# Middle block: engine orders rearranged and the first weight split moved into its end; cross attention: two cached key tiles per prompt unit

## The chip, the cores and the metric

The kernel runs on one core of one Trainium2 chip, as one launch. The metric is device time in microseconds (us) of that core, from a few timed runs of the whole launch; beside them stands one execution taken by the hardware profiler, from which every row below is read.

## The reference

One decoder layer for two groups of sequences that share the weights: a prompt of 1024 positions, and 8 sample sequences of 4 new positions each (32 rows). All is float32, D_MODEL is 1024.

```python
def parallel_mixer(xn, ...):            # sub-layer 1
    z = xn @ w_in                       # -> q, k, v (12 heads of 64), u (256 SSM channels)
    ...                                 # dilated attention in 3 head groups; a sample row
                                        # reads its keys and values from a cache
    alpha = softmax(stack(lses, 2), 2)  # over the triple of groups
    attn = stack(outs, 2) * alpha
    y, h_re, h_im = s5_scan(u, s0_re, s0_im, p)
    zs = gelu(y); ssm_out = zs * sigmoid(zs @ w_glu + b_glu)
    return concatenate([rmsnorm(attn), rmsnorm(ssm_out)]) @ w_out
def cross_attention(hn, mkv, p):        # sub-layer 2: 4 heads of 256, 256 memory tokens
    q = rmsnorm(hn @ w_xq) / 16
    pr = softmax(q @ k.T)               # prompt: k, v from mem_prompt; sample: cache_mem_kv
    return (pr @ v) @ w_xo
def conv_ffn(hn, ...):                  # sub-layer 3
    up = hn @ w_up; c = conv3(up)
    return (silu(gate) * val) @ w_down
```

## The kernel before, in words

The stages follow each other with a barrier between: projection (`block_project`), middle block (`block_middle`: state-space part, sample attention over the cache, gates, norms, and the transposition of the mixer's output into `XH`/`XL`), a dense stage (`block_dense`, "moq": w_out, memory keys and values, w_xq), cross attention (`block_cross`), a dense stage for w_xo ("x"), and the feed-forward part. Inside a stage each engine has its own list of instructions, written out by hand in a function of its own, and runs it strictly in that order; semaphores order the engines against each other. Nothing is scheduled by a program.

A weight matrix multiplication is split in three: each operand is kept as a high part (ScalarE, ACT, copies it to a rounded format: `WH`, `XH`) and the rest (VectorE, DVE, subtracts: `WL`, `XL`). A weight block of 256 columns is loaded to `wstage`, split on ACT (`WH`, L1723) and DVE (`WL`, L1795), and TensorE (PE) starts on a block when its `WL` is there. The first block of "moq" (w_out) is loaded to `wstage` at the end of the middle block and split after the barrier.

In the middle block the sample attention goes by 28 pairs of cached key tiles: PE transposes a pair (L1327), ACT copies it out (`take_keys`, L915), PE multiplies it with the queries (L1338, weights are the keys, the moving operand has 2 to 8 columns). `keys(first, last)` runs some of the pairs; the state-space work stands between. On ACT `squares(g)` (L926) squares the attention output of head group g, once DVE's `sum_squares(g-1)` (L1149) has read the buffer before. DVE rescans the states in two halves (L1168 to L1188), and `sum_squares(1)` comes behind both. PE's `tz_p` products (L1419) need both halves' first readings (`l_r`). In the last part PE, for each of 9 row tiles, makes a gate product (L1505), DVE adds a bias and multiplies, `scale(a)` (L1263) scales one of 24 attention pieces which GpSimd (POOL, L903) then multiplies with the gains; ACT squares the gated rows for their norm (L1019), takes roots (L1022), copies the sample attention's output from two banks (`oS`, L1036). Then `take_head` (ACT, L1029) and `take_rest` (DVE, L1297) split 33 transposed pieces (L1540) into `XH` and `XL`, over four banks in rotation.

In cross attention a prompt unit is one row tile with one head (32 units): PE scores (L2032), DVE maximum, ACT exponential (L1969), DVE normalisation, PE transposition (L2041), PE weighing with the values (L2052), ACT and DVE take the output. One cached key tile of the samples goes along with each unit: transposition (L2063, from the ring of 6 loads), ACT copy (L1976), product with 4 query columns (L2073). When all 32 units are through, the sample scores are transposed, go through the softmax as a 33rd unit, and PE multiplies the 32 cached value tiles (L2105, 4 columns each) one after another; then comes the barrier.

Of the kernel before, what the change touches and what calls it, by code (L numbers as in the profile page):

```python
# [654 lines left out]
def block_middle(nc, I, O, S):  # L655
# [40 lines left out]
    with ExitStack() as c:  # L696
# [33 lines left out]
        w3 = sb("w3", [P, A])  # L730
# [27 lines left out]
        w_sub, w_ex, w_ms, w_rt = sem("w_sub"), sem("w_ex"), sem("w_ms"), sem("w_rt")  # L758
# [150 lines left out]
        def _(act):  # L909
# [55 lines left out]
            take_keys(16, 22)  # L965
# [6 lines left out]
            act.wait_ge(w_sub, 1)  # L972
            nc.scalar.activation(w1[:], w1[:], ACT.Exp).then_inc(w_ex, 1)
# [7 lines left out]
            for g in range(G):  # L981
# [7 lines left out]
            act.wait_ge(w_ms, 1)  # L989
            nc.scalar.activation(w3[:], w3[:], ACT.Sqrt).then_inc(w_rt, 1)  # L990
# [3 lines left out]
                .then_inc(pt_c, 1)  # L994
            act.wait_ge(y_ok, 4)
# [7 lines left out]
            for j in range(TILES + 2):  # L1003
# [8 lines left out]
                if j >= 2:  # L1012
# [18 lines left out]
            act.wait_ge(v_p, UNITS)  # L1031
            for g in range(G):
                for hp in range(2):
                    for hh in range(2):
                        ps = slice(64 * hh, 64 * hh + 64)
                        ins = nc.scalar.activation(oS[ps, 2 * g + hp],  # L1036
                                                   bank[hp][ps, 64 * g + TS * hh:64 * g + TS * hh + TS], ACT.Copy)
                ins.then_inc(o_c, 1)
# [11 lines left out]
            for k in range(8, len(work)):  # L1050
                take_head(k)

        @blk.vector
        def _(dve):
# [8 lines left out]
            x = [sm[:, k] for k in range(24)]  # L1063
            dve.wait_ge(ld_lam, S["n_lam"])
# [12 lines left out]
            nc.vector.memset(Qbd[:], 0.0).then_inc(q_zero, 1)  # L1077
            dve.wait_ge(q_zero, 1)
            for hh in range(2):
                ps = slice(64 * hh, 64 * hh + 64)  # L1080
                nc.vector.tensor_copy(Qbd[ps, :, :, hh], qkS[ps, :, 0]).then_inc(q_bd, 1)
# [127 lines left out]
            dve.wait_ge(st_r, n_stat)  # L1209
            lse = [al[:, :, g, 0] for g in range(G)]  # L1210
            link(nc.vector.tensor_tensor(w2[:], lse[0], lse[1], ALU.max))
            link(nc.vector.tensor_tensor(w2[:], w2[:], lse[2], ALU.max))
            for g in range(G):
                ins = nc.vector.tensor_tensor(w1[:, :, g], lse[g], w2[:], ALU.subtract)
            ins.then_inc(w_sub, 1)
# [9 lines left out]
            dve.wait_ge(w_ex, 1)  # L1225
            link(nc.vector.tensor_tensor(w2[:], w1[:, :, 0], w1[:, :, 1], ALU.add))
            link(nc.vector.tensor_tensor(w2[:], w2[:], w1[:, :, 2], ALU.add))
            link(nc.vector.reciprocal(w2[:], w2[:]))
            for g in range(G):
                link(nc.vector.tensor_tensor(w1[:, :, g], w1[:, :, g], w2[:], ALU.mult))  # L1230
# [4 lines left out]
            for g in range(G):  # L1235
                link(nc.vector.tensor_tensor(al[:, :, g, 0], w1[:, :, g], w1[:, :, g], ALU.mult))
                link(nc.vector.tensor_tensor(al[:, :, g, 1], al[:, :, g, 1], al[:, :, g, 0], ALU.mult))
# [10 lines left out]
            nc.vector.tensor_tensor(ysb[0:TS, NT], ysb[0:TS, NT], glS[:], ALU.add).then_inc(ysm_ok, 1)  # L1248
            link(nc.vector.tensor_tensor(w2[:], al[:, :, 0, 1], al[:, :, 1, 1], ALU.add))
# [4 lines left out]
            link(nc.vector.reciprocal(w3[:], w3[:]))  # L1254
# [13 lines left out]
            for j in range(TILES + 2):  # L1268
# [9 lines left out]
                scale(6 + j, 7 + j)  # L1278
            scale(17, A)
# [29 lines left out]
            for k in range(10, len(work)):  # L1309
                take_rest(k)  # L1310
# [243 lines left out]
def block_dense(nc, I, O, S, stages):  # L1554
# [41 lines left out]
    with ExitStack() as c:  # L1596
# [35 lines left out]

        def split_before(s):
# [7 lines left out]
        def _(sp):  # L1641
# [4 lines left out]
            def load_weights(b):  # L1646
                sp.wait_ge(w_lo, b)
                st, j = blocks[b]
                sp.dma_start(wstage[:], weight_block(I, weights[st], j)).then_inc(w_ld, 16)
# [50 lines left out]
        def _(act):  # L1700
# [15 lines left out]
            def split_weights(b):  # L1716
                if b:
                    act.wait_ge(w_ld, 16 * b)
                else:
                    act.wait_ge(S["w_next"], 16 if has_m else 32)  # L1720
# [36 lines left out]
            split_weights(0)  # L1757
# [32 lines left out]
        def _(dve):  # L1790
            link = linker(dve, c_dve)

            def split_weights(b):
                dve.wait_ge(w_hi, b + 1)
# [26 lines left out]
            split_weights(0)  # L1821
# [31 lines left out]
        def _(pe):  # L1853
# [58 lines left out]
def block_cross(nc, I, O, S):  # L1912
# [3 lines left out]
    ring, kTx, sTx, Pm, PT = S["cross_over"]  # L1916
    bank = S["bank"]
    SC, TRB, OO, TRK = bank[0:2], bank[2:4], bank[4:6], bank[6]
    NU = NT * X + 1
    RING = 6  # L1920
    loads = [(kv, b, h) for kv in range(2) for b in range(DB) for h in range(X)]
    NL = DB * X
    with ExitStack() as c:
# [3 lines left out]
        st = c.enter_context(nc.sbuf_tensor("st6", [P, 4, NU], F32))  # L1927
        r_ld = [sem(f"r_ld{i}") for i in range(RING)]
        sp_, mx, ex, pn = sem("s"), sem("mx"), sem("ex"), sem("pn")
        tp, tc, op, oh, ol = sem("tp"), sem("tc"), sem("op"), sem("oh"), sem("ol")  # L1930
        kp, kc, ks, vp = sem("kp"), sem("kc"), sem("ks"), sem("vp")
        sc_ = sem("sc")
        c_dve = sem("c_dve")
        blk = c.enter_context(nc.Block())

        def out_place(Xt, u):
            if u == NU - 1:
                return Xt[:, :, SEQ:T]
# [3 lines left out]
        def out_bank(u):  # L1942
            if u == NU - 1:
                return OO[u % 2][:, 0:8 * TS].rearrange("p (k n) -> p k n", k=8)
            return OO[u % 2][:, 0:2 * P].rearrange("p (k n) -> p k n", k=2)

# [13 lines left out]
        def _(act):  # L1960
# [4 lines left out]
            def exps(u):  # L1965
                act.wait_ge(mx, u + 1)
                if u >= 2:
                    act.wait_ge(tp, u - 1)
                nc.scalar.activation(Pm[:, u % 2], SC[u % 2][:, 0:2 * P], ACT.Exp, bias=st[:, 1, u:u + 1],  # L1969
                                     scale=1.0 / 16, accum_out=st[:, 2, u:u + 1]).then_inc(ex, 1)  # L1970

            def take_keys(j):
                act.wait_ge(kp, j + 1)
# [5 lines left out]
            for u in range(NU - 1):  # L1979
                take_keys(u)  # L1980
                exps(u)
                if u >= 2:
                    take_output(u - 2)
            act.wait_ge(ks, NL)
            nc.scalar.activation(sTx[:], bank[7][:, 0:2 * P], ACT.Copy).then_inc(sc_, 1)
            exps(NU - 1)
            for u in range(NU - 3, NU):
                take_output(u)

        @blk.vector  # L1990
        def _(dve):
            link = linker(dve, c_dve)

            def maxima(u):
                dve.wait_ge(sp_, u + 1)
                link(nc.vector.tensor_reduce(st[:, 0, u:u + 1], SC[u % 2][:, 0:2 * P], AX.X, ALU.max, negate=True))
# [655 lines left out]
```

## Time and profile before

| | |
|---|---|
| median of 3 timed runs | 2151.79 us (2150.81 to 2152.84) |
| the profiled execution: its own time | 2154.55 us |
| its span, first to last instruction | 2152.9 us |
| PE busy (matmul) | 1995.6 us, 93% of the span |
| PE weight loads busy | 1856.9 us, 86% |
| DVE, ACT, POOL busy | 965.4 us (45%), 671.2 us (31%), 244.8 us (11%) |
| mean granted clock of PE | 0.896 of full speed |

The profile's own time is the span and 1.65 us around it, and stands 2.76 us above the median of the timed runs. "Busy" counts overlapped stretches of an engine once. The granted clock is the share of PE's full 2.4 GHz that it was given; 0.50 is 1.2 GHz. A float32 matmul stands in the trace as two records and a float32 transposition as one.

### The profile page before, as it was taken

The numbers are of one execution on the slowest core, as the hardware profiler recorded it, in microseconds if no ns is written. First come the engines' busy times: TensorE is split into PE (matmuls) and PEld (weight loads), VectorE is DVE, ScalarE is ACT, GpSimd is POOL, SyncE is SP. The second block draws the span as 40 slices with busy tenths as digits, with TensorE's granted clock in tenths as the row PEclk, the third lists the DMA queues.
The fourth block names the chain that finished last, engine by engine and source line by source line (L and its number), as shares of the span: only waits on it lengthen the run. The fifth ranks groups of instructions, "written<-read, shape, count | busy, mean of one in ns | idle before, by whom it ended". The sixth has DMA issues, their size and how long they took to land. (4 is left out here: it accounts for less than half of the span.)

```text
span 2152.9 us, 32099 instructions
## 1 busy us (share of the span) xinstructions
PE 1995.6 (93%) x12704; PEld 1856.9 (86%) x12704; DVE 965.4 (45%) x2020; ACT 671.2 (31%) x1575; POOL 244.8 (11%) x561
## 2 busy tenths in 40 slices
PE   5899999976999599899899898999999999999997
PEld 4798999866789499899899897989988998899886
DVE  5614445447021643644352126355455545554554
ACT  5324333322131532544342104322322232223221
POOL 2502505125100100000000000000000000000000
PEclk9999999955555699999997698999999999999998
DMA  4211100012213242220323310221211121112102
GB/s 139 62 38 43 45 17 21 7 58 89 41 51 106 74 159 69 69 89 1 93 79 104 107 40 20 62 59 32 60 30 58 32 60 30 57 32 60 30 21 82
DMA packets 135728, 125.24 MB, mean 58 GB/s; under 512 B 15284, under 2 KB 128080, under 8 KB 135602
## 3 DMA queue, kind: packets, MB, share of 16 engines
q1 hardware_dynamic: 129986, 109.28, 16.6%
q0 software_dynamic: 5632, 14.44, 2.1%
q8 instruction: 76, 1.25, 0.2%
q14 instruction: 34, 0.28, 0.0%
HBM read 112.43 MB, written 10.60 MB: 57 GB/s over the span
## 5 line engine op out<-in xcount | busy, mean ns | idle before, releaser
L2419 PE MATMUL bank<-XH,WH 128*128 128x352 f32 x1056 | 343.7, 326 | 0.0
L2419 PE MATMUL bank<-XL,WH 128*128 128x352 f32 x1056 | 339.6, 322 | 0.0
L2419 PE MATMUL bank<-XH,WL 128*128 128x352 f32 x1056 | 339.4, 321 | 0.0
L1899 PE MATMUL bank<-WH,XH 128*128 128x256 f32 (+1 forms) x864 | 250.7, 290 | 22.5 <-DVE WL L1795 22.5
L1899 PE MATMUL bank<-WL,XH 128*128 128x256 f32 (+1 forms) x864 | 246.8, 286 | 0.0
L1899 PE MATMUL bank<-WH,XL 128*128 128x256 f32 (+1 forms) x864 | 245.4, 284 | 0.0
L627 PE MATMUL bank<-WH,XH 128*128 128x256 f32 (+3 forms) x648 | 211.5, 326 | 7.7 <-DVE WL L433 7.7
L2350 DVE TENSOR_TENSOR hres<-hres,bank 128x512 f32<-128x512 f32 (+1 forms) x198 | 135.7, 685 | 176.4 <-PE bank L2443 176.2
L627 PE MATMUL bank<-WL,XH 128*128 128x256 f32 (+3 forms) x648 | 203.9, 315 | 0.0
L627 PE MATMUL bank<-WH,XL 128*128 128x256 f32 (+3 forms) x648 | 202.6, 313 | 0.0
L2419 PEld LDWEIGHTS bank<-XH,WH 128*128 128x128 f32 x1056 | 199.2, 189 | 1.2
L2419 PEld LDWEIGHTS bank<-XL,WH 128*128 128x128 f32 x1056 | 199.4, 189 | 0.4
L2419 PEld LDWEIGHTS bank<-XH,WL 128*128 128x128 f32 x1056 | 198.8, 188 | 0.0
L1899 PEld LDWEIGHTS bank<-WH,XH 128*128 128x128 f32 (+1 forms) x864 | 158.7, 184 | 24.3 <-DVE WL L1795 23.5
L2443 PE MATMUL bank<-DH,AH 128*128 128x512 f32 (+1 forms) x396 | 158.9, 401 | 4.6 <-DVE co L2341 4.6
L1899 PEld LDWEIGHTS bank<-WH,XL 128*128 128x128 f32 (+1 forms) x864 | 159.1, 184 | 0.7
L1899 PEld LDWEIGHTS bank<-WL,XH 128*128 128x128 f32 (+1 forms) x864 | 158.4, 183 | 0.6
L2443 PE MATMUL bank<-DH,AL 128*128 128x512 f32 (+1 forms) x396 | 156.7, 396 | 0.0
L2443 PE MATMUL bank<-DL,AH 128*128 128x512 f32 (+1 forms) x396 | 156.6, 395 | 0.0
L627 PEld LDWEIGHTS bank<-WH,XH 128*128 128x128 f32 (+1 forms) x648 | 138.5, 214 | 11.3 <-issue 8.7
L627 PEld LDWEIGHTS bank<-WH,XL 128*128 128x128 f32 (+1 forms) x648 | 138.7, 214 | 1.9
L627 PEld LDWEIGHTS bank<-WL,XH 128*128 128x128 f32 (+1 forms) x648 | 138.6, 214 | 1.7
(440 smaller groups left out, 3433.8 us busy)
## 6 DMA issues: line engine op xcount, KB each, us to landing
wstage<-w_up SPq DMA_DIRECT2D x44, 512.0 KB, 5.1
ring<-cache_mem_kv SPq DMA_DIRECT2D x64, 256.0 KB, 2.9
dstage<-w_down POOLq DMA_DIRECT2D x22, 512.0 KB
wstage<-w_in SPq DMA_DIRECT2D x10, 1024.0 KB, 5.0
ringS<-cache_kv_dil SPq DMA_DIRECT2D x16, 512.0 KB, 6.9
wstage<-w_xkv SPq DMA_DIRECT2D x8, 1024.0 KB, 5.4
ringS<-cache_kv_dil SPq DMA_DIRECT2D x48, 128.0 KB, 2.7
xin<-x_prompt SPq DMA_DIRECT2D x8, 512.0 KB, 3.5
```

The costliest lines, as they stand in the source:

```text
L627: ins = nc.tensor.matmul(out, x, w[:, :, k] if pair else w[:, load % 2, k], start=k == 0 and j == 0, stop=k == KT - 1 and j == 2)
L1899: ins = nc.tensor.matmul(MM[s % 3][:r, 0:WB], x[:, k, cols], w[:, b % 2, k], start=k == 0 and i == 0, stop=k == KT - 1 and i == 2)
L2350: nc.vector.tensor_tensor(dst, dst, bank[6 + u % 2][:rows(t)], ALU.add).then_inc(y, 1)
L2419: ins = nc.tensor.matmul(bank[3 * g + j][:, 0:CH], w[:, slot, k, P * g:P * g + P], x[:, k, CH * j:CH * j + CH], start=k == 0 and i == 0, s ...
L2443: ins = nc.tensor.matmul(bank[6 + u % 2][:r, :], x[:, s, P * t:P * t + r], w[:, s, 512 * half:512 * half + 512], start=s == 0 and i == 0, ...
```

## The change

In the middle block: the clearing and filling of `Qbd` go to the head of DVE's list. On ACT the order of key pairs and squares changes. The weights of the triple (`w1`, `w2`, `w3`) are computed later on both engines, behind the sample softmax and the last `take_y`, and their root is taken by Ln and Exp with one Newton step in place of Sqrt and a reciprocal. ACT's squares of the gated rows go into the gate loop two tiles behind, and `oS` is copied ahead of the roots. DVE's `scale` does two pieces per tile from the seventh on. ACT and DVE split the first w_out block between `take_head(21)` and `(22)`, and `take_rest(22)` and `(23)`; "moq" starts without its own first split.

In cross attention two key tiles go with each unit, from the third on (`KEYS`, `LEAD`), the sample scores take the place of unit 19 (`AT`), and the 128 products with cached values are spread over the units from 22 on (`FIRST`), two at a time, into a bank of their own. The ring has 10 slots, not 6.

```diff
@@ block_middle, ACT
-            take_keys(8, 10)
+            take_keys(8, 16)
             squares(1)
-            take_keys(10, 13)
-            squares(2)
-            take_keys(13, 16)
             for q in range(4):
                 act.wait_ge(tz_p, q + 1)
...
-            take_keys(16, 22)
+            take_keys(16, 19)
+            squares(2)
+            take_keys(19, 22)
...
-            for j in range(TILES):
-                n = rows(j)
-                act.wait_ge(so, j + 1)
-                nc.scalar.activation(gate(j)[:n], ysb[:n, j], ACT.Square, accum_out=nrm[:n, 0, j:j + 1])\
-                    .then_inc(so_q, 1)
+                if j >= 4:
+                    i = j - 4
+                    n = rows(i)
+                    act.wait_ge(so, i + 1)
+                    nc.scalar.activation(gate(i)[:n], ysb[:n, i], ACT.Square, accum_out=nrm[:n, 0, i:i + 1])\
+                        .then_inc(so_q, 1)
...
-            for k in range(8, len(work)):
+            for k in range(8, 22):
+                take_head(k)
+            act.wait_ge(S["w_next"], 16)
+            nc.scalar.activation(S["WH"][:, 0], S["wstage"][:], ACT.Copy).then_inc(S["w_first_hi"], 1)
+            for k in range(22, len(work)):
                 take_head(k)
@@ block_middle, DVE
-                scale(6 + j, 7 + j)
-            scale(17, A)
+                scale(min(A, 6 + 2 * j), min(A, 8 + 2 * j))
@@ block_dense, PE
                 if s == 0 or steps[s - 1][3] != b:
-                    pe.wait_ge(w_lo, b + 1)
+                    if b == 0 and has_m:
+                        pe.wait_ge(S["w_first"], 1)
+                    else:
+                        pe.wait_ge(w_lo, b + 1 - done_before)
@@ block_cross, PE
+            for v in range(NV + 2):
+                keys(KEYS * (v - LEAD))
+                if v == AT - 1:
+                    sample_scores(KEYS * (v - LEAD) - 1)
+                if v < NV:
+                    scores(v)
+                if v < AT - 1:
+                    sample_scores(KEYS * (v - LEAD) - 1)
+                keys(KEYS * (v - LEAD) + 1)
+                if 0 < v <= NV:
+                    transpose_p(v - 1)
+                if v >= FIRST:
+                    sample_values(2)
+                sample_scores(KEYS * (v - LEAD))
+                if prompt(v - 2) is not None:
+                    weigh(prompt(v - 2), v >= FIRST)
+            sample_values(4 * NL)
```

ACT's list in the middle block, before: the rows from the copies of `WBR`/`WBI` to the second group of six key pairs. `kTcS` is the copied key pair, `sq` the squares, `R` the four `tz` copies.

```order
362 L953 ACTIVATE WBR<-bank 128x512 x2
363 L953 ACTIVATE WBI<-bank 128x512 x2
364 L915 ACTIVATE kTcS<-bank 128x512 x2
365 L926 ACTIVATE sq<-att 128x2048
366 L915 ACTIVATE kTcS<-bank 128x512 x3
367 L926 ACTIVATE sq<-att 128x2048
368 L915 ACTIVATE kTcS<-bank 128x512 x3
369 L963 ACTIVATE R<-bank 16x4x128 x4
370 L915 ACTIVATE kTcS<-bank 128x512 x6
```

The same place of ACT's list in the changed kernel.

```order
362 L953 ACTIVATE WBR<-bank 128x512 x2
363 L953 ACTIVATE WBI<-bank 128x512 x2
364 L915 ACTIVATE kTcS<-bank 128x512 x8
365 L926 ACTIVATE sq<-att 128x2048
366 L960 ACTIVATE R<-bank 16x4x128 x4
367 L915 ACTIVATE kTcS<-bank 128x512 x3
368 L926 ACTIVATE sq<-att 128x2048
369 L915 ACTIVATE kTcS<-bank 128x512 x3
```

The second and third squares have moved behind key pair 15 and key pair 18.

PE's list in cross attention, before: one unit in the middle of the stage. `ring` is a cached key tile, `kTx` its copy, `PT` the transposed probabilities.

```order
4592 L2032 MATMUL bank<-kmT,qxT 128x256 x2
4593 L2073 MATMUL bank<-qxT,kTx 128x4 x4
4594 L2041 MATMUL bank<-ident,Pm 128x128 x2
4595 L2052 MATMUL bank<-PT,Vm 128x128 x4
4596 L2063 MATMUL bank<-ident,ring 128x128 x4
```

The same in the changed kernel: a unit of the part with keys.

```order
4608 L2123 MATMUL bank<-ident,ring 128x128 x4
4609 L2082 MATMUL bank<-kmT,qxT 128x256 x2
4610 L2135 MATMUL bank<-qxT,kTx 128x4 x4
4611 L2123 MATMUL bank<-ident,ring 128x128 x4
4612 L2096 MATMUL bank<-ident,Pm 128x128 x2
4613 L2135 MATMUL bank<-qxT,kTx 128x4 x4
4614 L2107 MATMUL bank<-PT,Vm 128x128 x4
```

And a unit of the changed kernel's part with cached values (`PTs` are the samples' transposed probabilities), which before stood as 128 products behind the last unit.

```order
4670 L2082 MATMUL bank<-kmT,qxT 128x256
4671 L2096 MATMUL bank<-ident,Pm 128x128 x2
4672 L2152 MATMUL bank<-PTs,ring 128x4 x2
4673 L2107 MATMUL bank<-PT,Vm 128x128
4674 L2152 MATMUL bank<-PTs,ring 128x4 x2
4675 L2107 MATMUL bank<-PT,Vm 128x128
4676 L2152 MATMUL bank<-PTs,ring 128x4 x2
4677 L2107 MATMUL bank<-PT,Vm 128x128
4678 L2152 MATMUL bank<-PTs,ring 128x4 x2
4679 L2107 MATMUL bank<-PT,Vm 128x128
4680 L2152 MATMUL bank<-PTs,ring 128x4 x2
4681 L2082 MATMUL bank<-kmT,qxT 128x256
```

Each unit has gained a second tile's four transpositions and four products in the first part, and twelve products of 4 columns in the second.

## Rows read from the trace of the kernel before

**Rows 1.** Busy time by stretch: middle block, cross attention (us, busy, clock, DMA)

```profile
466.80:738.00 271.20, 234.10 (x1208) 200.19 (x1208) 111.88 (x259) 81.31 (x179) 68.00 (x96) 0.54 0.24 68
1041.50:1211.80 170.30, 161.77 (x1092) 157.45 (x1092) 60.74 (x197) 50.38 (x132) 0.00 (x0) 0.81 0.34 106
```

**Rows 2.** Waits of PE, 420 to 760 us (total, times, longest)

```profile
PE bank L1338 <- ACT kTcS L915: 17.5, 2, 16.2
...
PE bank L1548 <- ACT oS L1036: 10.4, 1, 10.4
PE bank L1899 <- DVE WL L1795: 8.8, 1, 8.8
PE bank L1365 <- DVE Qbd L1081: 3.6, 1, 3.6
```

**Rows 3.** ACT in order of time, 506 to 543 us (start, us)

```profile
535.78 1.91 ACT L926 ACTIVATE sq<-att 128x2048 f32<-128x2048 f32 x1 [15.68 <-DVE st L1149]
```

**Rows 4.** DVE in order of time, the same stretch

```profile
525.01 0.68 DVE L1171 TENSOR_TENSOR R<-EI,bank 128x512 f32<-128x512 f32 x1
...
533.47 2.28 DVE L1149 TENSOR_REDUCE st<-sq 128x32 f32<-128x2048 f32 x1
```

**Rows 5.** PE in order of time, the same stretch

```profile
516.24 0.66 PE L1327 MATMUL bank<-ident,ringS 128*128 128x128 f32 x4
...
517.55 0.63 PE L1327 MATMUL bank<-ident,ringS 128*128 128x128 f32 x4
...
539.95 1.09 PE L1327 MATMUL bank<-ident,ringS 128*128 128x128 f32 x4
...
542.47 0.60 PE L1419 MATMUL bank<-CAR,BpR 64*16 64x128 f32 x2
```

**Rows 6.** Single lines: ns min/median/max, first and last start in us

```profile
L1419 PE MATMUL bank<-CAI,BpI x32: 414/416/418, 542.9 to 555.0; 64*16 64x128 f32 x32
L1514 PE MATMUL bank<-ident,ysb x18: 289/421/454, 653.7 to 697.1; 128*128 128x128 f32 x16, 32*128 32x32 f32 x2
L997 ACT ACTIVATE ysb<-ysb x1: 1910/1910/1910, 636.9 to 636.9; 128x2048 f32<-128x2048 f32 x1
```

**Rows 7.** DVE and ACT in order of time, 703 to 719 us

```profile
707.00 6.45 DVE L1263 TENSOR_TENSOR att<-att,w 128x256 f32<-128x256 f32 x8
...
714.90 3.64 DVE L1289 SCALAR_TENSOR_TENSOR ysb<-ysb,nrm,gain_bc 128x256 f32<-128x256 f32 x9
```

```profile
708.91 1.28 ACT L1022 ACT_TABLE_LOAD   x1
714.15 0.21 ACT L1022 ACTIVATE nrm<-nrm 128x8 f32<-128x8 f32 x1 [3.96 <-DVE nrm L1282]
...
714.35 2.42 ACT L1036 ACTIVATE oS<-bank 64x32 f32<-64x32 f32 x12
```

**Rows 8.** ACT, DVE and PE in order of time, 736 to 747 us

```profile
740.05 1.28 ACT L1714 ACT_TABLE_LOAD   x1 [2.59 <-PEq L2583]
741.34 1.91 ACT L1723 ACTIVATE WH<-wstage 128x2048 fp32r<-128x2048 f32 x1
```

```profile
743.28 2.29 DVE L1795 TENSOR_TENSOR WL<-wstage,WH 128x2048 fp32r<-128x2048 f32 x1 [4.90 <-ACT WH L1723]
```

```profile
745.63 0.58 PE L1899 MATMUL bank<-WH,XH 128*128 128x256 f32 x1 [8.83 <-DVE WL L1795]
```

**Rows 9.** Busy time by stretch in cross attention: 90 us of units, the cached values

```profile
1060.00:1150.00 90.00, 90.00 (x719) 87.12 (x718) 51.42 (x166) 42.69 (x110) 0.00 (x0) 1.00 0.26 80
1157.40:1211.80 54.40, 54.38 (x256) 54.30 (x256) 0.29 (x1) 0.00 (x0) 0.00 (x0) 0.50 0.41 126
```

**Rows 10.** Single lines of PE and ACT in cross attention

```profile
L2063 PE MATMUL bank<-ident,ring x128: 272/273/474, 1047.9 to 1148.5; 128*128 128x128 f32 x128
```

```profile
L1976 ACT ACTIVATE kTx<-bank 128x512 f32<-128x512 f32 x28 | 16.7, 597 | 1.5
```

```profile
L2032 PE MATMUL bank<-kmT,qxT 128*128 128x256 f32 x112 | 28.8, 380 | 0.0
```

More of the change, by code:

```diff
@@ L1002, in _ @@
                                      ACT.Copy).then_inc(f_s, 1)
-            for j in range(TILES + 2):
+            for j in range(TILES + 4):
                 if j < TILES:
@@ L1063, in _ @@
             x = [sm[:, k] for k in range(24)]
+            nc.vector.memset(Qbd[:], 0.0).then_inc(q_zero, 1)
+            dve.wait_ge(q_zero, 1)
+            for hh in range(2):
+                ps = slice(64 * hh, 64 * hh + 64)
+                nc.vector.tensor_copy(Qbd[ps, :, :, hh], qkS[ps, :, 0]).then_inc(q_bd, 1)
             dve.wait_ge(ld_lam, S["n_lam"])
@@ L1308, in _ @@
                                            ALU.mult, ALU.mult).then_inc(as_n, 1)
-            for k in range(10, len(work)):
+            for k in range(10, 23):
+                take_rest(k)
+            dve.wait_ge(S["w_first_hi"], 1)
+            nc.vector.tensor_tensor(S["WL"][:, 0], S["wstage"][:], S["WH"][:, 0].bitcast(F32), ALU.subtract)\
+                .then_inc(S["w_first"], 1)
+            for k in range(23, len(work)):
                 take_rest(k)
@@ L1977, in take_keys @@
                     .then_inc(kc, 1)
[L1979 to L1988, printed above, removed]
+            for v in range(NV + 3):
+                if prompt(v - 3) is not None:
+                    take_output(prompt(v - 3))
+                take_keys(KEYS * (v - LEAD))
+                if v == AT - 1:
+                    act.wait_ge(ks, NL)
+                    nc.scalar.activation(sTx[:], SB[:, 0:2 * P], ACT.Copy).then_inc(sc_, 1)
+                if v < NV:
+                    exps(v)
+                take_keys(KEYS * (v - LEAD) + 1)
+            act.wait_ge(vp, NL)
+            nc.scalar.activation(XH[:, :, SEQ:T], sample_out, ACT.Copy).then_inc(soh, 1)
         @blk.vector
@@ L2025, in _ @@
+            dve.wait_ge(soh, 1)
+            nc.vector.tensor_tensor(XL[:, :, SEQ:T], sample_out, XH[:, :, SEQ:T].bitcast(F32), ALU.subtract)\
+                .then_inc(ol, 1)
         @blk.tensor
         def _(pe):
[L2027 to L2034 removed]
@@ L2036, in transpose_p, with scores @@
-            def transpose_p(u):
-                pe.wait_ge(pn, u + 1)
-                if u >= 2:
-                    pe.wait_ge(tc, u - 1)
+            def scores(v):
+                if v >= 2:
+                    pe.wait_ge(ex, v - 1)
+                u = prompt(v)
+                if u is None:
+                    pe.wait_ge(sc_, 1)
+                    for m in range(2):
+                        ins = nc.tensor.transpose(SC[v % 2][:, P * m:P * m + P], sTx[:, P * m:P * m + P], ident[:])
+                else:
+                    i, h = u // X, u % X
+                    for e in range(2):
+                        ins = nc.tensor.matmul(SC[v % 2][:, 0:2 * P], qxT[:, 2 * h + e, P * i:P * i + P],
+                                               kmT[:, 2 * h + e], start=e == 0, stop=e == 1)
+                        if e == 0 and v >= FIRST:
+                            sample_values(2)
+                ins.then_inc(sp_, 1)
@@ L2092, in _ @@
[L2092 to L2108 removed]
+            next_value = 0
@@ new lines, in sample_values @@
+            def sample_values(n):
+                nonlocal next_value
+                for i in range(next_value, min(4 * NL, next_value + n)):
+                    j, e, m = i // 4, i // 2 % 2, i % 2
+                    _, b, h = loads[NL + j]
+                    if i == 0:
+                        pe.wait_ge(tcs, 1)
+                    if i % 4 == 0:
+                        pe.wait_ge(r_ld[(NL + j) % RING], 16 * ((NL + j) // RING + 1))
+                    col = TS * (2 * h + e) + DT * b
+                    ins = nc.tensor.matmul(SB[:, col:col + DT], ring[:, (NL + j) % RING, m, P * e:P * e + P],
+                                           PTs[:, m, TS * h + DT * b:TS * h + DT * b + DT],
+                                           start=m == 0, stop=m == 1)
+                    if i % 4 == 3:
+                        ins.then_inc(vp, 1)
+                    next_value = i + 1
```

241 lines of the change are left out of this document (120 added, 121 removed).

## The prediction, made before the changed kernel ran

> **What bounds the kernel now.** I read the page first (PE 93% busy, clock 0.896), then busy time by stretch, the waits of PE, the order of time around each wait, and single lines for counts. In the two stages that the change touches PE is busy for most of the time, so what counts is its idle stretches and its clock: the middle block takes 271.2 us at 0.54 and cross attention 170.3 us at 0.81 [rows 1]. In the middle block PE's idle time is few and large: 16.2 us in which a key product waits for ACT's copy, 10.4 us for the copies of `oS`, 8.8 us for the first weight split behind the barrier, 3.6 us for `Qbd` [rows 2]. In cross attention the units run at 1.00 with PE busy for 90.00 of 90 us, but the 256 records of the cached values run at 0.50 and take 54.4 us [rows 9].
>
> **Middle block, start.** `Qbd` is filled before DVE waits for anything, so the 3.6 us [rows 2] go. What comes next, the small transpositions, needs DMAs of which the trace shows no wait; I take the whole 3.6, with 0 as the lower bound.
>
> **The 16.2 us.** On ACT `squares(2)` stands with three key pairs behind it in the queue, and ACT idles 15.68 us before it, until 535.78 [rows 3]: it needs `sum_squares(1)`, which DVE starts at 533.47 behind both scan halves [rows 4]. PE is stuck behind ACT's queue. In the new order six pairs (10 to 15) go through. PE reaches them at 516.24 [rows 5] less 3.6, 512.6. A pair costs 1.31 us (517.55 less 516.24) at the higher clock and 2.52 at the lower (542.47 less 539.95) [rows 5]. I take the higher, since these pairs follow the same wide products that had raised the clock before: 7.9 us, to 520.5. Then `tz_p`, which now must not wait for DVE: its second half needs DVE's reading done, 525.01 and 0.68 us [rows 4], less 3.6, so 522.1; the first half keeps PE until 526.8. It took 12.5 us (542.5 to 555.0) [rows 5, 6], so it ends at 533.0 in place of 555.0: a gain of 22.0 with the 3.6 in it. With pairs at the lower clock it is 7.3 less, 14.7; that is the lower bound. `squares(2)` is met three pairs later, about 540.5, when `sum_squares(1)` is done (535.75 less 3.6), so it costs ACT 1.91 us against a pair's 2.52 on PE: nothing.
>
> **Triple weights later.** ACT and DVE now do them ahead of the gelu. The gelu started at 636.9, and PE first needs it at 653.7; with its own 1.91 us [rows 6] 14.9 us are free. The chain that is put before it is about 20 DVE operations on 288 columns or fewer, and on ACT two table loads and three small operations. By the nearest rows, 0.40 us for DVE on 256 columns (3.64 for 9) and 1.28 for a load [rows 7], that is at most 8 + 2.6 + 1.2, 11.8 us, below 14.9. Cost nothing; what went beyond would be paid one for one.
>
> **Norm and oS.** Before, DVE did eight `scale` until 713.45 (707.00 and 6.45), so the root came at 714.15, DVE's nine norm products ended at 718.54, and only then `take_rest` could free banks [rows 7]. Now no `scale` is left when DVE reaches 707.00, the last gated row is ready there, and of ACT's nine squares, which went on until the load at 708.91 [rows 7], one is left (I put 0.4, as DVE's for that size). Then ACT copies `oS` (2.42) and loads the table (1.28): root at 711.1. PE's wait for `oS` shrinks from 10.4 to about 3.4 us, but the stall moves: PE waits again for banks until the norm products (3.64 us) are through. So the gain is 714.15 less 711.1, 3.0 us, not 7.
>
> **The split.** Before, PE starts "moq" at 745.63; ACT's first instruction behind the barrier is at 740.05 [rows 8]. I let PE start there: 5.5 us. In the middle block the split stands in the take_head/take_rest pipeline, where four banks give little slack: 1.91 on ACT and 2.29 on DVE [rows 8], less 0.4 caught up, 3.8 us. Net 1.7; bounds 5.5 (all hidden) and 1.3 (none). The next block's load also no longer waits for this split.
> Sum of the middle block: 22.0 + 3.0 + 1.7 = 26.7 us.
>
> **Cross attention.** Nothing is removed but time at 0.50. In 90 us at 1.00 PE did 719 records, of which 112 are the 256-column scores [rows 9, 10], which I count double: 90 / (719 + 112) = 0.108 us per record. The cached values cost 54.4 / 256 = 0.2125 us each at 0.50, twice that: a record with 4 columns costs as much as one with 128. At 1.00 they would take 256 x 0.108 = 27.7 us: 26.7 gained. `LEAD` lets PE do two units' scores and one transposition while the first key tile is on its way; it arrives at 1047.9 [rows 10], so this is 10 records, 18 counted, worth 1.9 us. The pauses around the sample softmax I leave as they are: they now fall on the three light units 19 to 21. One more copy on ACT and DVE ends the stage, 0.8 us (twice DVE's 0.40). Sum 26.7 + 1.9 - 0.8 = 27.8 us. ACT gets 0.60 us per unit more [rows 10], on 1.54 (42.69 busy in 27.8 units of 30 counted records [rows 9]), while the unit grows from 3.24 to 42 x 0.108 = 4.5 us: no bound. The DMA share of 0.26 [rows 9] grows to 0.37: no bound either.
>
> Sum 26.7 + 27.8 = 54.5: 2154.55 less 54.5 is 2100.1 for the profiled execution. That stood 2.76 above the median of the runs, so I forecast 2097 for the median.
>
> **The clock.** All of the gain in cross attention hangs on 1.00 holding while the values are mixed in. The rows show both ends. With 8 of 26 records of a unit narrow (4 columns) it held for 90 us; with all narrow it fell and stayed down, though PE was busy for 54.38 of 54.40 us [rows 9]. The changed kernel has 16 of 38 narrow with keys and 24 of 38 in the value part: between. "TensorE: Matmul & The Clock Gate" of the Trainium skill (Part 1, The HAM clock gate, and HAM oscillation) says that the clock falls when PE goes idle and that a PE kept busy keeps 2.4 GHz. By that rule the values would have run at 1.00 before and the mixing would gain nothing of the 26.7; the row with 0.50 at full busy time contradicts it, and the measurement decides. The sum above uses only the row.
>
> **Rivals.**
> (1) The clock falls inside the value part (128 products at 12 per unit, 10.7 units of 4.5 us, 48 us in all) and stays down. From where it falls each us costs one more: 0 to 48 us lost, 2097 to 2145, middle 2121. For it: 24 of 38 is nearer to all than to 8 of 26. Against: wide records stand between every four narrow ones. 0.28.
> (2) A new wait takes back part of the middle block's 26.7: the pairs at the lower clock (7.3), a key load not there yet, or POOL late with the scaled pieces. 2103 to 2113. 0.08.
> (3) Slower: the clock is low when cross attention starts (0.50 behind the barrier) and the new mix does not raise it. The whole stage is 104 us of units (32 x 30 counted records) and 27.7 of values at 1.00, 132 in all, and at 0.50 takes 132 more: 2097 + 132, less about 3 that the start costs anyway, 2226. Against: before it rose at once, and keys, scores and weighing stand side by side for 20 counted records. It decides when 55 us of work run at the low clock: the value part and 1.5 units before it. 0.04.
> (4) The change does nothing, since stalls reappear elsewhere at full size: the 16.2 could only do so if `tz_p` waited for DVE, against [rows 4]. 0.01.
>
> **Numbers.** 0.59 for the forecast with its own range 2088 to 2108; 0.28, 0.08, 0.04, 0.01 for the rivals. The range goes to 2086 below (split hidden, +3.8; a stage start with more luck of the clock) and to 2138 above, which leaves out the last fifth of rival 1 and rival 3. Faster by over 0.2% (4 us, about what a measurement of this kernel can tell) 0.95; within 0.01; slower 0.04.
>
> **What would show it.** PE's waits: the 16.2 and 3.6 gone, the one for `oS` near 3 and a new one of about 4 at L1540's successor, the 8.8 near 3. `tz_p` ending about 533. Cross attention about 142 us with 1.00 from its first 10 us to the end. Wrong would be: 0.50 inside the value part, or a wait of over 2 us for a ring load.

## The result and the profile after

Five timed runs of the changed kernel gave a median of 2140.50 us (2133.65 to 2143.64), five of the kernel before 2150.81 us (2147.90 to 2152.84). The ratio is 0.9951, with a 95% interval from 0.9937 to 0.9965: 10.3 us faster. The prediction was 2097, its range 2086 to 2138; the result lies 2.5 us above the range.

The profiled execution of the changed kernel took 2143.64 us by its own time, with a span of 2142.1 us, against 2154.55 and 2152.9 before. So spans differ by 10.8 us, and the trace has the whole difference. PE was busy for 2014.0 us in place of 1995.6, with as many instructions (12704), and the mean granted clock went down from 0.896 to 0.892.

The first view is busy time by stretch of the profile after; the columns are those of [rows 1]: from and to, length, then PE, PE's weight loads, DVE, ACT and POOL busy with counts, the granted clock, the DMA share and GB/s. The two rows answer to [rows 1]: the middle block from its first small transpositions to the last head, and cross attention.

```profile
466.70:721.30 254.60, 235.81 (x1208) 200.75 (x1208) 111.01 (x263) 85.08 (x182) 68.00 (x96) 0.53 0.26 73
1020.20:1201.60 181.40, 177.99 (x1092) 168.88 (x1092) 57.19 (x196) 50.02 (x131) 0.00 (x0) 0.76 0.33 99
```

The middle block has become 16.6 us shorter. Cross attention, with the same 1092 records, has become 11.1 us longer, and its clock has gone from 0.81 to 0.76. Read by parts it answers to [rows 9]: the part with two key tiles a unit, the first 9.6 us with values mixed in, and the rest of the value part.

```profile
1046.00:1106.00 60.00, 59.44 (x491) 57.68 (x489) 23.68 (x81) 27.78 (x67) 0.00 (x0) 1.00 0.38 107
1109.70:1119.30 9.60, 9.31 (x77) 8.74 (x76) 4.35 (x16) 2.47 (x8) 0.00 (x0) 1.00 0.39 119
1119.30:1197.80 78.50, 78.50 (x335) 74.39 (x334) 15.83 (x54) 8.16 (x26) 0.00 (x0) 0.50 0.20 60
```

A record is narrow here when 4 columns move. The units with 16 narrow records in 38 held 1.00 throughout. The units with 24 in 38 ran at 1.00 for 9.6 us, in which PE was busy for 9.31, and then at 0.50 for 78.5 us, in which PE was busy for 78.50 us: the clock did not fall for want of work. At 1.00 these 78.5 us would be 39. Before, 54.4 us ran at 0.50 [rows 9], and they held values only. Now units that used to run at 1.00 run at 0.50 as well.

Waits of PE in the middle block of the profile after (total, times, longest), against [rows 2]:

```profile
PE bank L1553 <- DVE XL L1305: 7.1, 4, 4.2
PE bank L1340 <- DMA ringS<-cache_kv_dil: 4.4, 2, 3.4
PE bank L1561 <- ACT oS L1028: 4.1, 1, 4.1
PE bank L1922 <- PEq L2651: 3.2, 1, 3.2
```

The 16.2 and the 3.6 us are gone, the wait for `oS` has gone from 10.4 to 4.1, the one at the stage start from 8.8 to 3.2. Two have come in their place: 4.2 us for DVE's `XL` in the heads, where the longest such wait was 1.2, and 3.4 us for a key load (`ringS`). The latter ends at 485.2 us, 12 us behind the place where PE had waited for `Qbd` (473.2).

```profile
PE bank L1540 <- DVE XL L1297: 2.4, 4, 1.2
```

Two single lines of the profile after give the places in time (ns min/median/max, first and last start in us). The `tz_p` products answer to [rows 6]; the last of them starts at 539.0 in place of 555.0. The first scores of cross attention stood at 1048.8 us before and stand at 1020.8, but they now run ahead of the first key tile; that tile's transposition starts at 1026.6 in place of 1047.9, 21.3 us earlier.

```profile
L1432 PE MATMUL bank<-CAI,BpI x32: 414/416/417, 526.9 to 539.0; 64*16 64x128 f32 x32
L2082 PE MATMUL bank<-kmT,qxT x128: 379/382/774, 1020.8 to 1192.7; 128*128 128x256 f32 x128
```

### The profile page after: what moved, and what is told of

The parts are those of the page before. It is cut to its first block and busy times, and to the rows that moved or that the text cites. A ratio compares the mean times of both kernels' runs of the same rounds, so it can differ in the third digit from the quotient of the medians.

```text
span 2142.1 us, 32101 instructions
## 1 busy us (share of the span) xinstructions
PE 2014.0 (94%) x12704; PEld 1870.2 (87%) x12704; DVE 959.0 (45%) x2023; ACT 673.5 (31%) x1577; POOL 246.0 (11%) x561
```

## Experiments

Twelve kernels ran, each in five rounds against the kernel before, whose median was 2149.67, 2149.04 and 2149.56 us in the three groups (1 to 4, 5 to 8, 9 to 12). Each group ran on a chip of its own.

**1 and 2: each half of the change alone.** No edit of single lines: number 1 has the middle block, the moved split and everything else of the changed kernel, with `block_cross` and its buffers from before; number 2 is the reverse.

> The changed kernel's middle block, with its moved first weight split, ahead of the old cross attention. Theory (the parts add up, and the loss is all in cross attention): in the profile after, the key reads of cross attention begin at 1026.6 in place of 1047.9 us, so this kernel is 21.3 us ahead of before and keeps that: 2150.8 less 21.3 is 2129.5 us. Rival (the middle block's gain is paid back later by itself, and the new cross attention costs nothing): about the 2140.5 us of the full change. By my prediction's sum, 26.7, it would be 2124.

Measured: 2123.96 us (2120.69 to 2127.69), ratio 0.9878 [0.9864, 0.9892].

> The changed kernel's cross attention behind the old middle block. Theory (the clock falls in the value part and makes the stage slower than it was): cross attention takes 175.0 us in the profile after (1026.6 to 1201.6) against 163.9 before (1047.9 to 1211.8), so 2150.8 plus 11.1 is 2162 us, between 2150 and 2166 as the clock falls later or earlier. Rival (the stage gains its 27.8 us as predicted and something else lost it): 2123 us.

Measured: 2162.28 us (2149.17 to 2165.21), ratio 1.0044 [1.0026, 1.0062].

The middle block gains 25.7 us, and the new cross attention loses 12.6; together that is 13.1 against 10.3 for the full change, no more apart than its runs, which spread over 10 us. Nearly all of the missing gain lies in cross attention. Number 2's eight runs spread further, from 2149.17 to 2165.21; the two shortest have the highest mean granted clock (0.898 and 0.899, the others 0.893 to 0.895), so how much of the stage runs at 0.50 differs from one execution to the next. My expectation of 21.3 us for the first came from one profile; the prediction's 26.7 was nearer.

**3: the values behind the last unit again.** Two key tiles a unit stay.

```diff
-    FIRST = AT + 3
+    FIRST = NV + 9
```

> The changed kernel with all products on cached values behind the last unit, as before the change; two key tiles a unit stay. Theory (mixing the values into the units brings the clock down for the units too): the units run at 1.00 to their end and only the 256 value records run at 0.50, for 54.4 us. At 1.00 throughout the stage would be 175.0 less half of the 78.5 us from 1119.3 to 1197.8, about 136; with the values at 0.50 26.7 more, about 163: 12 us less than the full change, 2128 us. Rival (the clock falls when the key part ends, values or not): the same time as the full change, 2140 us, with 0.50 from about 1115 us on.

Measured: 2123.57 us (2121.82 to 2126.63), ratio 0.9878 [0.9863, 0.9892]: 16.9 us below the full change. Busy time by stretch in this kernel, the units without keys and then the values:

```profile
1100.00:1130.00 30.00, 28.72 (x190) 24.22 (x190) 23.70 (x83) 12.64 (x41) 0.00 (x0) 1.00 0.00 1
1134.30:1182.50 48.20, 48.20 (x227) 48.12 (x226) 0.00 (x0) 0.00 (x0) 0.00 (x0) 0.50 0.37 114
```

The units hold 1.00 though DVE and ACT are busier around them and PE is idle for 1.3 of 30 us. It is the mixing of the values, at this rate, that brings them down. And the time is that of number 1: two key tiles a unit, `LEAD` and `AT` by themselves are worth 0.4 us, which is within the noise.

**4: more work.** A product of 256 columns that nobody reads, in three of the six places of a unit.

```diff
+            def pad():
+                nc.tensor.matmul(TRK[:, 0:2 * P], qxT[:, 0, 0:P], kmT[:, 0], start=True, stop=True)
...
                         if e == 0 and v >= FIRST:
                             sample_values(2)
+                            pad()
...
                         if spread:
                             sample_values(2)
+                            if m == 0:
+                                pad()
```

> The changed kernel with 37 more products of 256 columns among the value products, whose results go to the bank that the key part has left and are never read. They are 74 records of about 0.21 us at 1.00, 16 us of work more. Theory (the share of narrow records brings the clock down): with the filler the clock holds at 1.00 to the end, 39 us come back and 16 are paid: 2140.5 less 23 is 2117 us. If it holds for a part of the way, up to 2140. Rival (the clock falls for another reason, such as the time that PE has been busy): the filler runs at 0.50 as well and costs 32 us: 2172 us.

Measured: 2116.32 us (2112.72 to 2117.39), ratio 0.9837 [0.9825, 0.9850]. With 74 records more the kernel is 24.2 us faster. Its value part by busy time:

```profile
1110.00:1170.00 60.00, 60.00 (x444) 56.92 (x445) 17.60 (x60) 9.50 (x30) 0.00 (x0) 1.00 0.33 95
```

60 us at 1.00 with the same narrow records, more weight loads and more time of full busy: none of these three brings the clock down by itself. What changed is how many wide records stand among the narrow ones: 24 of 44 records in a unit are narrow here, in place of 24 of 38, and still in the same runs of four.

**5 and 6: wide value products.** The operands change roles. A tile's probabilities, 4 columns, stand in a zeroed block of 32 columns (`PTw`) and are the weights; the 256 columns of the cached values move. Heads go to PSUM partitions 0, 32, 64 and 96, batches add up in place, and at the end the [128, 256] result is copied and transposed twice. Number 5 mixes one such product into each of the six places, number 6 has all 64 behind the last unit. Both have a ring of 6.

```diff
-                    ins = nc.tensor.matmul(SB[:, col:col + DT], ring[:, (NL + j) % RING, m, P * e:P * e + P],
-                                           PTs[:, m, TS * h + DT * b:TS * h + DT * b + DT],
-                                           start=m == 0, stop=m == 1)
+                    ins = nc.tensor.matmul(SB[TS * h:TS * h + TS, 0:2 * P], PTw[:, m, h, TS * b:TS * b + TS],
+                                           ring[:, (NL + j) % RING, m], start=b == 0 and m == 0, stop=b == DB - 1 and m == 1)
```

> The changed kernel with the roles of the value product's operands exchanged: the probabilities of one batch and head, 32 columns of which 4 are not zero, are loaded as weights, and the 256 columns of the cached values move. 64 products of 256 columns take the place of 128 of 4, with as many records (128 instead of 256) counted double, so the same work at 1.00; two small transpositions and a copy at the stage's end are more, about 1.5 us. The ring has 6 tiles instead of 10 to make room. Theory (narrow moving operands bring the clock down): 1.00 to the end of the stage, so the 39 us come back: 2140.5 less 39 plus 1.5 is 2103 us. Rival (a busy PE that reads new weights for each product falls to 0.50 all the same): 2140 to 2143 us. A ring that is now too short would show as DMA waits in the key part.

Measured: 2117.92 us (2115.16 to 2123.46), ratio 0.9865 [0.9849, 0.9881].

> As the kernel with wide value products, but all of them behind the last unit, as before the change put them. Theory: if the width of the moving operand decides, 64 wide products in a row hold 1.00 as well, and mixing is worth nothing by itself: within 3 us of the mixed form, 2103 us. Rival (mixing was needed, whatever the width): the tail of 27.7 us runs at 0.50 and takes 55: about 2130 us.

Measured: 2100.77 us (2095.81 to 2110.45), ratio 0.9788 [0.9770, 0.9806].

Busy time of number 5's value part, and of number 6's row of values:

```profile
1105.00:1170.00 65.00, 65.00 (x264) 29.06 (x263) 17.61 (x61) 9.48 (x30) 0.00 (x0) 1.00 0.33 105
```

```profile
1126.00:1153.20 27.20, 22.54 (x129) 10.30 (x128) 0.52 (x2) 0.38 (x1) 0.00 (x0) 1.00 0.78 251
```

The clock holds at 1.00 in both, where 256 narrow records in a row had 0.50. The exchange of roles also shortened the weight loads (29.06 of 65 us, against 74.39 of 78.5), but number 4 held 1.00 with 56.92 of 60 us of them: in these kernels the clock went by the width of what moves, as the theory said. But number 5 came out 15 us above its 2103: at full clock its value part took 79.6 us, and 264 records in 65 us are fewer than number 4's 444 in 60. Mixing wide products singly costs something of its own. Number 6 is near its 2103, but 17 us below number 5, where the theory had them within 3: its half on the clock held, its half on the place did not. In number 6 PE waited 4.6 us for loads, which came at 251 GB/s.

**7: narrow values at half rate.** One in each of the six places, 12 of 26 records of a unit; 52 products are left for the end. One of the three places:

```diff
-                            sample_values(2)
+                            sample_values(1)
```

> The changed kernel with one narrow value product in each of the six places of a unit instead of two: 76 of the 128 products are mixed in, 52 stand behind the last unit. Theory (it is the share of narrow records that decides, between 8 of 26, which held, and 24 of 38, which fell): with 12 of 26 the clock holds in the units, and the last 52 products (104 records of 0.2125 us, 22 us) run at 0.50, 11 us more than at 1.00: 2140.5 less 39 plus 11 is 2112 us. Rival (any unit without key tiles falls): 0.50 from about 1120 us on, 2140 us.

Measured: 2105.94 us (2100.12 to 2106.96), ratio 0.9790 [0.9777, 0.9804]. The units, and then the last values:

```profile
1110.00:1147.00 37.00, 37.00 (x297) 35.49 (x297) 19.10 (x64) 10.28 (x32) 0.00 (x0) 1.00 0.39 122
1150.30:1167.40 17.10, 17.10 (x81) 17.04 (x81) 0.00 (x0) 0.00 (x0) 0.00 (x0) 0.50 0.13 43
```

1.00 as long as the units last, 0.50 once the narrow records stand alone. Whether the share of narrow records counts or how many stand in a row (two here, four in the full change) this run does not tell; number 4 held with four in a row. One number in three places makes the full change 34.6 us faster.

**8, 9 and 10: the parts of the middle block.** Each is number 1 with one part as before: the split of the first w_out block behind the barrier; `squares(2)` between the key pairs (below); the filling of `Qbd` behind DVE's copies.

```diff
-            take_keys(8, 16)
+            take_keys(8, 10)
             squares(1)
+            take_keys(10, 13)
+            squares(2)
+            take_keys(13, 16)
...
-            take_keys(16, 19)
-            squares(2)
-            take_keys(19, 22)
+            take_keys(16, 22)
```

> The kernel with the new middle block and the old cross attention (2124.0 us), with the first weight split back behind the barrier. My prediction gave the moved split 1.7 us (5.5 at the stage's start less 3.8 in the heads): 2125.7. Rival (the heads hide the split whole, as in the profile after PE's wait at the stage's start is 3.2 in place of 8.8 us): 5.5 us, 2129.5. Other rival (nothing, since the stage's later waits for the split of the second half give it back): 2124.

Measured: 2128.86 us (2127.60 to 2130.27), ratio 0.9909 [0.9894, 0.9924].

> The kernel with the new middle block and the old cross attention (2124.0 us), with ACT's squares(2) put back between the key pairs 10 to 12 and 13 to 15, so that ACT's queue stops there again. By my prediction's sum this order was worth 22.0 less the 3.6 of Qbd, 18.4 us: 2142.4. By the profile after, where tz_p ends 16.0 us earlier and the part before it starts 1.6 us earlier, it is worth 14.4: 2138.4. Rival (the stall reappears elsewhere at full size, so the order is worth little): 2126.

Measured: 2142.50 us (2140.55 to 2145.90), ratio 0.9970 [0.9960, 0.9980].

> The kernel with the new middle block and the old cross attention (2124.0 us), with the filling of Qbd back behind DVE's other copies. My prediction gave its move 3.6 us: 2127.6. Rival (a key load that is 3.4 us late takes its place: in the profile after PE waits for ringS there and the next part starts only 1.6 us earlier than before): 1.6 us or less, 2124 to 2125.6.

Measured: 2124.43 us (2123.71 to 2128.78), ratio 0.9888 [0.9872, 0.9903].

Against number 1's 2123.96 the split is worth 4.9 us, the order of the squares 18.5, `Qbd` 0.5; each of these differences is uncertain by about 4 us, so that by the times alone only the order of the squares is well clear of the noise. Waits of PE in the middle block show the mechanism. Number 9 first, then number 1 and number 10:

```profile
PE bank L1352 <- ACT kTcS L915: 16.4, 2, 16.0
```

```profile
PE bank L1340 <- DMA ringS<-cache_kv_dil: 5.2, 2, 4.2
```

```profile
PE bank L1378 <- DVE Qbd L1087: 3.6, 1, 3.6
```

With the old squares the stall of 16 us is back whole. In number 10 the wait for `Qbd` is back and the one for `ringS` is not in the list: PE reached the six key pairs at 507.2 us with it and at 510.1 without (number 1). The time is spent in one wait or in the other, and taking away the one for `Qbd` gave nothing that the traces show.

**11: wide products in groups.** Number 5, with a unit's six wide products in one place.

```diff
                 if v >= FIRST:
-                    sample_values(1)
+                    sample_values(6)
...
-                        if e == 0 and v >= FIRST:
-                            sample_values(1)
...
-                        if spread:
-                            sample_values(1)
```

> The kernel with wide value products mixed into the units (2117.9 us), with a unit's six wide products in one place instead of six. Mixed singly the 128 records took about 0.35 us each at 1.00 (79.6 us from the last key score to the last weighing, less 34.8 that the units take without them, over 128), in a row 0.21. Theory (what costs is each change between a weight of 32 columns and one of 128): 11 changes each way instead of 64, so five sixths of the 17 us come back: 2103 us, near the 2100.8 of the kernel with all at the end. Rival (the mixed records cost more wherever they stand, since other engines' waits are in the way): 2118.

Measured: 2084.57 us (2082.93 to 2089.16), ratio 0.9700 [0.9686, 0.9714]. This is 33 us below number 5, of which the theory had only 15, and the fastest kernel of the study. The trace shows two causes. PE in order of time (start, us, how many records), number 5 first, then number 11:

```profile
1130.36 0.49 PE L2120 MATMUL bank<-PT,Vm 128*128 128x128 f32 x2
1130.77 0.62 PE L2164 MATMUL bank<-ring,PTw 128*32 128x256 f32 x2
1131.32 0.49 PE L2120 MATMUL bank<-PT,Vm 128*128 128x128 f32 x2
```

```profile
1109.38 1.08 PE L2160 MATMUL bank<-ring,PTw 128*32 128x256 f32 x12
1110.38 1.16 PE L2118 MATMUL bank<-PT,Vm 128*128 128x128 f32 x8
1111.38 1.03 PE L2095 MATMUL bank<-kmT,qxT 128*128 128x256 f32 x4
1112.24 0.38 PE L2107 MATMUL bank<-ident,Pm 128*128 128x128 f32 x2
1112.56 1.83 PE L2160 MATMUL bank<-ring,PTw 128*32 128x256 f32 x12
1114.32 1.16 PE L2118 MATMUL bank<-PT,Vm 128*128 128x128 f32 x8
```

In number 5 two weighing records and two wide ones take 0.96 us (1130.36 to 1131.32). Number 11 gives the price of each alone: a weighing record 0.12 us (eight from 1110.38 to 1111.38), a record of 256 columns 0.21 (four scores from 1111.38 to 1112.24). Two of each would be 0.67, so each lone wide product costs 0.3 us more, and 64 of them 19. And in number 11 the twelve wide records of a group take 1.00 us (1109.38 to 1110.38), 0.08 each, where records of the same width take 0.21 in the scores: they run side by side, which is worth 17 us over 128 records (an estimate). Nine of the eleven groups take 1.00 us; the one from 1112.56 is one of the two that take 1.7, and in both the weight loads of the later products begin late, behind the landing of a cached tile. The two causes make 36 us, less 1.5 for the two long groups, and from the last key product to the last weighing the two profiled executions differ by 32.2 (79.6 and 47.4). In number 6 four begin within a few hundredths of a microsecond; its 16 first records in ns and us, and the first four in order of time:

```profile
L2164 PE MATMUL bank<-ring,PTw x16: 379/379/403, 1126.0 to 1126.7; 128*32 128x256 f32 x16
```

```profile
1126.04 0.44 PE L2164 MATMUL bank<-ring,PTw 128*32 128x256 f32 x4
```

Four records that last 0.38 us each are over within 0.44 us. "TensorEngine Tiling (Array Packing)" of the Trainium skill (Available Configurations, Key Properties, and When to Use Tiling) says that weights of 32 columns occupy a quarter of the array, that such quarters load and multiply in parallel, that small moving operands are a case for exchanging the roles, and that a change of the tiling mode drains TensorE. The trace agrees that they multiply in parallel: 4 records in 0.44 us. The 0.3 us for each product that stands alone between full-width ones fits the drain, but no run here separates it from the weight loads around it. In number 6 the loads then set the pace (27.2 us at a DMA share of 0.78); in number 11 they are hidden behind the units but for those two groups.

**12: both forms.** Batches 0 to 4 narrow at half rate in the units, batches 5 to 7 wide in a row behind them, a ring of 8.

```diff
+            for j in range(NARROW, NL):
...
+                for m in range(2):
+                    o = TS * (b - NB)
+                    ins = nc.tensor.matmul(TRK[TS * h:TS * h + TS, 0:2 * P], PTw[:, m, h, o:o + TS],
+                                           ring[:, (NL + j) % RING, m],
+                                           start=b == NB and m == 0, stop=b == DB - 1 and m == 1)
```

> The full change with the values of batches 0 to 4 as narrow products at half rate (one in each place of a unit, 80 in all), and those of batches 5 to 7 as 24 wide products behind the last unit; ring of 8 tiles. Theory: as the kernel at half rate (2105.9 us) up to the last unit at 1.00, then 4 narrow products and 48 wide records of 0.21 us, 11 us, in place of 104 narrow records at 0.50, about 21 us; two transpositions and two copies more cost 1.5: 2105.9 less 10 plus 1.5 is 2097.5 us. Rival (the clock falls in the units as it may when a run of light units follows, or the ring of 8 is short): 2106 or above.

Measured: 2095.13 us (2090.78 to 2096.70), ratio 0.9740 [0.9727, 0.9754]: near the 2097.5 expected, and 10.6 above number 11.

## Why the prediction was wrong

**The step that failed** is "1.00 holding while the values are mixed in", on which the forecast and its 0.59 hung. It held for 9.6 us of the value part, and cross attention, for which the sum had a gain of 27.8, became 12.6 us slower (number 2). My rival 1 had this mechanism with 0.28, and its time follows by its own rule, one us lost for each us of full-clock work behind the fall: 39 us, 2097 plus 39 is 2136. That lies inside my range: its end of 2138 left out the last 7 of the rival's 48 us, a seventh and not the fifth that I wrote. What carried the result out of the range is the rest of the sum, 4.5 us too low, for which I had left no room beside the rival's own cases. Number 4, where more work brought the clock back and 24.2 us with it, numbers 3 and 7, where fewer narrow records in a unit did, and numbers 5 and 6, where wide ones did, show the cause from four sides. I weighed 24 of 38 as lying between two known ends and took the wide records in between for protection. What I had was no evidence for it: of five mixes now measured, 8 of 26, 16 of 38, 12 of 26 and 24 of 44 held, 24 of 38 fell.

The rule that I had set against the trace, that a PE kept busy keeps 2.4 GHz ("TensorE: Matmul & The Clock Gate" of the Trainium skill, Part 1, The HAM clock gate), is contradicted again, by 78.50 us busy in 78.50 at 0.50.

**Middle block, 26.7 us: right in sum, in part by luck.** Number 1 measured 25.7. By single profiles the dense stage starts 22.2 us earlier in the profile after (723.4 against 745.6) and 26.4 in number 1 (719.2). The full change and numbers 1, 3 to 7, 11 and 12 share this middle block: in their nine profiles the last `tz_p` product starts between 529.9 and 539.0 us, and the profile after is the latest.
- `Qbd`, 3.6: wrong. 0.5 by number 10, and by the traces nothing: a late key load takes the time. This was my lower bound, and rival 2 had it.
- The stall, 18.4 of the 22.0: right in size, 18.5 by number 9, and by the traces 18.0 (`tz_p` begins at 540.3 in number 9 and at 522.3 in number 1). The way there was wrong. I had taken the higher clock for all six pairs, 7.9 us. The clock fell after two or three of them: they took 11.6 us in the profile after (514.9 to 526.5) and 13.2 in number 8 (507.2 to 520.4). In the profile after `tz_p` so ended at 539.0 and not at 533.0: the pairs began 2.3 us later than my 512.6, behind the key load, and took 3.7 longer.
- Norm and `oS`, 3.0: consistent, not separately tested. From the end of `tz_p` to the start of the last transposed piece it was 181.5 us before and 178.8 in number 8, which has no split in between: 2.7. The new wait of about 4 us at L1540's successor is there, 4.2.
- Triple weights: no wait on them is among PE's.
- The split, 1.7: too small by the traces, which have 3.5; number 8 has 4.9, uncertain by about 4. The stage's start gave 5.6 (9.1 from that last piece to the first product before, 3.5 after), as predicted; in the heads the split cost 2.1 and not 3.8 (180.9 in number 1 against 178.8).

The last transposed piece and the last `tz_p` product by single lines, the piece of the kernel before, then number 8 and number 1:

```profile
L1540 PE MATMUL bank<-ident,att x48: 272/421/477, 704.9 to 736.5; 128*128 128x128 f32 x48
```

```profile
L1423 PE MATMUL bank<-CAI,BpI x32: 414/416/418, 520.8 to 532.9; 64*16 64x128 f32 x32
L1544 PE MATMUL bank<-ident,att x48: 272/420/478, 683.1 to 711.7; 128*128 128x128 f32 x48
```

```profile
L1432 PE MATMUL bank<-CAI,BpI x32: 414/416/418, 522.7 to 534.8; 64*16 64x128 f32 x32
L1553 PE MATMUL bank<-ident,att x48: 417/421/477, 684.7 to 715.7; 128*128 128x128 f32 x48
```

In number 8 `tz_p` ended at 532.9, against the 533.0 predicted. That is luck: the six pairs took 5.3 us more than predicted, and began 5.4 us earlier, since PE was at 0.95 from 500 to 510 us, where it was at 0.50 before; no run shows that the change brought that about. The six pairs in ACT's list, in order of time in the profile after (the idle time before each and what ended it in brackets):

```profile
515.62 0.60 ACT L915 ACTIVATE kTcS<-bank 128x512 f32<-128x512 f32 x1 [9.06 <-PE bank L1340]
516.90 0.60 ACT L915 ACTIVATE kTcS<-bank 128x512 f32<-128x512 f32 x1 [0.69 <-PE bank L1340]
518.18 0.60 ACT L915 ACTIVATE kTcS<-bank 128x512 f32<-128x512 f32 x1 [0.69 <-PE bank L1340]
520.16 0.60 ACT L915 ACTIVATE kTcS<-bank 128x512 f32<-128x512 f32 x1 [1.38 <-PE bank L1340]
522.61 0.60 ACT L915 ACTIVATE kTcS<-bank 128x512 f32<-128x512 f32 x1 [1.86 <-PE bank L1340]
525.06 0.60 ACT L915 ACTIVATE kTcS<-bank 128x512 f32<-128x512 f32 x1 [1.86 <-PE bank L1340]
```

**Cross attention at 1.00, 136.1 us: right as a price.** 175.0 us from the first key tile to the end, less the 39 that 0.50 cost, is 136. The 26.7 us for the values at 1.00 is borne out, and not reached: number 4 gets it back and pays 16 of it for its filler. `LEAD`, 1.9 in the sum, was worth nothing that numbers 1 and 3 can tell apart.

**The sum by its parts:** 26.7 became 25.7, and 27.8 became a loss of 12.6. Without the 39 us the measured 2140.5 would be 2101.5, 4.5 above the forecast. Of these the middle block is 1.0 and cross attention beyond the 39 is 1.4; the rest is no more than these runs differ by.

## What to carry to other kernels

Do not spread narrow products (few moving columns) over work that runs at the full clock without asking what they do to the clock of that work: before, only they ran slowly, and afterwards everything did. Where a row shows 0.50 with PE fully busy, look at the width of the moving operands, exchange the roles of weights and moving operand if one side is narrow, and keep products with a narrow weight together. And when a forecast hangs on a state between two known ends, the whole of its other case belongs in the range, with what the rest of the sum may be off on top of it.

## What was not expected of the hardware

- 74 extra records of 256 columns made the kernel 24.2 us faster (number 4 against the full change).
- 12 wide records with weights of 32 columns, to three groups of output partitions, took 1.00 us in place of 2.5 at 0.21 each; all 128 occupy 13.3 us of PE in number 11 and 39.6 in number 5, at the same clock:

```profile
L2160 PE MATMUL bank<-ring,PTw 128*32 128x256 f32 x128 | 13.3, 385 | 0.0
```

```profile
L2164 PE MATMUL bank<-ring,PTw 128*32 128x256 f32 x128 | 39.6, 391 | 0.0
```

- Full-width and quarter-width weights in turn cost 0.3 us for each lone product. What part of this is the wait for the array to empty and what part the weight load that then lies open was not separated.
